# State-space weight tables made by GpSimd in the prompt attention, input weights by VectorE, output kernels during the scan

## The diff under test

SyncE's loads of B (`bt`) and C (`craw`) are issued before attention. VectorE computes the exponentials and angles before the first head, the gain after head 0 and the powers after head 1. GpSimd makes `bb` and all of `Y` behind them, in attention. TensorE transposes C, and ScalarE copies it to `cc`, in head 0. After attention VectorE makes both parts of each `Xn`, and ScalarE the copies to `Sj` and `Kst`. The diagonal term of the output kernels becomes a matrix product (`dd`). TensorE makes the output kernels behind the last input product instead of ahead of the first. Buffers get other addresses, which the diff below leaves out.

```diff
 def p_sp(e):                      # SyncE, ahead of attention
     ...
+    for i, n in enumerate(["c_re", "c_im"]):
+        for k in range(4):
+            for r in range(2):
+                e.dma_start(craw[:, i, k, r * 64:r * 64 + 64],
+                            a[n][0].rearrange("(gp r) c n -> r gp c n", r=2)[r, 8 * k:8 * k + 8]).then_inc(
+                    S("c_raw"), 16)
+    for i, n in enumerate(["b_re", "b_im"]):
+        e.dma_start(bt[:, i, :, :], a[n][0].rearrange("(gp r) n c -> (r n) gp c", r=2)).then_inc(
+            S("bt_in"), 16)

 def p_pool(e):                    # GpSimd, in attention
     ...
+    e.wait_ge(S("bt_in"), 32)
+    e.wait_ge(S("gain"), 1)
+    sh = [P, GP, GC]
+    kr, ki = (prm[:, i, :].unsqueeze(2).to_broadcast(sh) for i in (12, 13))
+    for (dst, x1, x2, op) in ((0, 0, 1, ALU.subtract), (1, 1, 0, ALU.add)):
+        own(nc.gpsimd.tensor_tensor(bb[:, dst], kr, bt[:, x1], ALU.mult))
+        own(nc.gpsimd.tensor_tensor(bbt[:, :, :], ki, bt[:, x2], ALU.mult))
+        ins = nc.gpsimd.tensor_tensor(bb[:, dst], bb[:, dst], bbt[:, :, :], op)
+        if dst == 0:
+            own(ins)
+    ins.then_inc(S("bb"), 1)
+    e.wait_ge(S("bb"), 1)
+    e.wait_ge(S("powers"), 1)
+    e.wait_ge(S("cc"), 2)
+    for i in range(2):
+        done = ("Y_re", "Y_im")[i]
+        for k in range(2):
+            gs = slice(GH * k, GH * k + GH)
+            sh = [P, GH, T + 1, GC]
+            pr, pi = (P9[:, :, x, gs].rearrange("p t g -> p g t").unsqueeze(3).to_broadcast(sh)
+                      for x in (0, 1))
+            cr, ci = (cc[:, x, gs, :].unsqueeze(2).to_broadcast(sh) for x in (0, 1))
+            y = Y[i][:, gs, :, :]
+            nc.gpsimd.tensor_tensor(y, (cr, ci)[i], pr, ALU.mult)
+            own(nc.gpsimd.tensor_tensor(ytmp[:, :, :, :], (ci, cr)[i], pi, ALU.mult))
+            nc.gpsimd.tensor_tensor(y, y, ytmp[:, :, :, :], (ALU.add, ALU.subtract)[i]).then_inc(S(done), 1)
+            e.wait_ge(S(done), k + 1)

 def p_pe(e):                      # TensorE, in attention
     ...
         turn(h)
+        if h == 0:
+            e.wait_ge(S("c_raw"), 256)
+            for i in range(2):
+                for k in range(4):
+                    mm = nc.tensor.transpose(ps[6 + i][:, k * P:k * P + P], craw[:, i, k, :], ident[:, :])
+                mm.then_inc(S("c_T"), 1)
         values(h)

 def p_dve(e):                     # VectorE, in attention
     prm_rows(e)
+    prm_exp(e, own)
+    prm_angle(e, own)
     ...
+        if h == 0:
+            prm_gain(e, own)
         if h == 1:
-            prm_exp(e, own)
-        if h == 2:
-            prm_angle(e, own)
-        if h == 3:
-            prm_gain(e, own)
-        if h == 4:
             prm_powers(e, own)

 def p_act(e):                     # ScalarE, in attention
     ...
+        if h == 0:
+            for i in range(2):
+                e.wait_ge(S("c_T"), i + 1)
+                nc.scalar.activation(cc[:, i], ps[6 + i][:, :].rearrange("p (g c) -> p g c", g=GP), ACT.Copy,
+                                     scale=(1.0, -1.0)[i]).then_inc(S("cc"), 1)

 def s_pe(e):                      # TensorE: the kernels behind inputs(NX - 1), no longer ahead of turn(0)
     ...
+            nc.tensor.matmul(acc[0:32, q * P:q * P + P], Kbd[:, 0, gp, :], Y[0][:, gp, 0:T, :], start=True,
+                             stop=False)
+            nc.tensor.matmul(acc[0:32, q * P:q * P + GC], dd[:, gp, :], eye16[:, :], start=False, stop=False,
+                             skip_group_check=True)
+            mm = nc.tensor.matmul(acc[0:32, q * P:q * P + P], Kbd[:, 1, gp, :], Y[1][:, gp, 0:T, :],
+                                  start=False, stop=True)

 def s_pool(e):                    # GpSimd: Y and Xn are gone
     ...
-    for k in range(2):
-        ...
-    for b in range(NX):
-        if b >= 2:
-            e.wait_ge(S("X_t"), b - 1)
-        x_part(e, own, nc.gpsimd, xtmp2, b, 1).then_inc(S("X_im"), 1)
     e.wait_ge(S("K_acc"), 8)
     e.wait_ge(S("k_out"), 32)
+    e.wait_ge(S("X_t"), NX)
+    e.wait_ge(S("s_acc"), NX)
     nc.gpsimd.memset(Hz[:, :, :, :, :], 0.0).then_inc(S("Hz0"), 1)

+def x_part(e, own, b):            # on VectorE alone
+    ...
+    nc.vector.tensor_tensor(xr_, pr, br, ALU.mult)
+    nc.vector.tensor_tensor(xtmp[:, :, :, :], pi, bi, ALU.mult)
+    nc.vector.tensor_tensor(xi_, pr, bi, ALU.mult)
+    own(nc.vector.tensor_tensor(xtmp2[:, :, :, :], pi, br, ALU.mult))
+    nc.vector.tensor_tensor(xr_, xr_, xtmp[:, :, :, :], ALU.subtract).then_inc(S("X_re"), 1)
+    nc.vector.tensor_tensor(xi_, xi_, xtmp2[:, :, :, :], ALU.add).then_inc(S("X_im"), 1)

 def s_dve(e):                     # VectorE
     ...
+    e.wait_ge(S("Y_re"), 2)
     e.wait_ge(S("Y_im"), 2)
+    e.wait_ge(S("eye16"), 1)
+    dsh = [32, GP, 32]
+    V.tensor_tensor(dd[:, :, :], ident[0:32, 0:32].unsqueeze(1).to_broadcast(dsh),
+                    d32[:, :].unsqueeze(2).to_broadcast(dsh), ALU.mult).then_inc(S("s_prm"), 1)
     for b in range(NX):
-        if 1 < b + 1 < NX:
-            xs(b + 1)
-        e.wait_ge(S("s_acc"), b + 1)
-        V.tensor_copy(Sj[:, :, :, 2 * b:2 * b + 2].rearrange("p j i q -> p q i j"),
-                      ps[b % 2][:, 0:4 * NJ].rearrange("p (q i j) -> p q i j", q=2, i=2)).then_inc(
-            S("S_ev"), 1)
+        x_part(e, own, b)
     e.wait_ge(S("S_ev"), NX)

 def s_act(e):                     # ScalarE
     ...
+    def state_inputs(b):
+        e.wait_ge(S("s_acc"), b + 1)
+        nc.scalar.activation(Sj[...], ps[b % 2][...], ACT.Copy).then_inc(S("S_ev"), 1)
     for b in range(NX):
         ...                       # XT[b % 2] <- ps[6 + b % 2]
+        if b:
+            state_inputs(b - 1)
+    state_inputs(NX - 1)
+    for b in range(8):
+        e.wait_ge(S("K_acc"), b + 1)
+        nc.scalar.activation(Kst[:, 4 * b:4 * b + 4, :], ps[4 + b % 2][0:32, :].rearrange(
+            "p (q w) -> p q w", q=4), ACT.Copy).then_inc(S("K_ev"), 1)
```

More of the change, by code:

```diff
@@ L698, in values @@
                     e.wait_ge(S("p_o"), h - 1)
+                else:
+                    e.wait_ge(S("cc"), h + 1)
                 for k in range(NT):
@@ L799, in program @@
         Sj = at("Sj", [P, NJ, 2, GP], W0 + 36864)
-        ytmp = [at(f"ytmp{i}", [P, GH, T + 1, GC], W0 + 36864 + 9216 * i) for i in range(2)]
-        expi = at("expi", [P, GP], W0 + 36864 + 8192, I32)
+        ytmp = at("ytmp", [P, GH, T + 1, GC], W0 + 36864)
+        bbt = at("bbt", [P, GP, GC], W0 + 119296)
+        dd = at("dd", [32, GP, 32], W0 + 115200)
+        expi = at("expi", [P, GP], R0 + 61056, I32)
+        expw = at("expw", [P, 3, GP], R0 + 60672)
         Z = at("Z", [P, G, NJ], W0 + 36864)
         Hz = at("Hz", [P, GP, 2, 2, NJ], W0 + 55296)
-        craw = at("craw", [P, 2, 4, P], W0 + 55296)
+        craw = at("craw", [P, 2, 4, P], W0 + 36864)
         Kst = at("Kst", [32, GP, T * GC], W0 + 59392)
@@ L808, in program @@
         U = at("U", [P, G, NJ], W0 + 92160)
[L809 to L812, removed]
+        Xn = [at(f"Xn{i}", [P, 2, 2, T, GC], W0 + 55296 + 2048 * i) for i in range(2)]
+        XT = [at(f"XT{i}", [P, 4, P], W0 + 87552 + 2048 * i) for i in range(2)]
+        xtmp = at("xtmp", [P, 2, T, GC], W0 + 121344)
+        xtmp2 = at("xtmp2", [P, 2, T, GC], W0 + 119296)
         wbd = at("wbd", [P, 8, 2, P], W0 + 110592)
@@ L815, in program @@
         Hst = at("Hst", [P, NCH + 1, 2, GP], R0 + 16384)
-        bb = at("bb", [P, 2, GP, GC], R0 + 33280)
-        bt = at("bt", [P, 2, GP, GC], R0 + 37376)
-        cc = at("cc", [P, 2, GP, GC], R0 + 41472)
+        bb = at("bb", [P, 2, GP, GC], W0 + 111104)
+        bt = at("bt", [P, 2, GP, GC], W0 + 40960)
+        cc = at("cc", [P, 2, GP, GC], W0 + 115200)
         Mb = [at(f"Mb{i}", [P, 8, P], R0 + 33280 + 4096 * i) for i in range(3)]
@@ L857, in s_sp @@
                         "b (gp r) n -> (b gp) (r n)", r=2)).then_inc(S("prm_in"), 16)
[L858 to L866, removed]
             for s in range(T):
@@ L876, in s_sp @@
             e.wait_ge(S("k_out"), 32)
-            e.wait_ge(S("X_re"), NX)
-            e.wait_ge(S("X_im"), NX)
             def z_store(q):
@@ L989, in s_pe @@
                 inputs(b)
+            e.wait_ge(S("Y_re"), 2)
+            e.wait_ge(S("Y_im"), 2)
+            for b in range(8):
+                if b >= 2:
+                    e.wait_ge(S("K_ev"), b - 1)
+                for q in range(4):
+                    gp = 4 * b + q
+                    acc = ps[4 + b % 2]
+                    nc.tensor.matmul(acc[0:32, q * P:q * P + P], Kbd[:, 0, gp, :], Y[0][:, gp, 0:T, :], start=True,
[4 more added lines that the diff above has]
+                                          start=False, stop=True)
+                mm.then_inc(S("K_acc"), 1)
             e.wait_ge(S("Hz"), 3)
@@ L1041, in s_pool @@
             nc.gpsimd.memset(Kbd[:, :, :, :], 0.0).then_inc(S("Kbd0"), 1)
-            e.wait_ge(S("s_prm"), 1)
-            e.wait_ge(S("cc"), 1)
```

(40 more changed lines are left out.)

## What the kernel has to compute

```python
def _s5(u, h0, a_re, a_im, log_dt, b_re, b_im, c_re, c_im, d_skip, w_glu, b_glu):
    ...
    dt = jnp.exp(log_dt.astype(f32))[:, None]
    mag = jnp.exp(a_re * dt)
    lam_re, lam_im = mag * jnp.cos(a_im * dt), mag * jnp.sin(a_im * dt)
    ...
    bb_re = k_re[..., None] * b_re - k_im[..., None] * b_im
    bb_im = k_re[..., None] * b_im + k_im[..., None] * b_re
    bu_re = jnp.einsum('blgc,gpc->blgp', u, bb_re)
    bu_im = jnp.einsum('blgc,gpc->blgp', u, bb_im)
    ...
    _, _, h_re, h_im = lax.associative_scan(combine, (ar, ai, bu_re, bu_im), axis=1)
    ...
    y = (jnp.einsum('gcp,blgp->blgc', c_re.astype(f32), h_re)
         - jnp.einsum('gcp,blgp->blgc', c_im.astype(f32), h_im)
         + d_skip.astype(f32) * u)
    z = jax.nn.gelu(y)
    ...
```

## Where the time went without the edit

| | |
|---|---|
| median of 3 runs | 3576.78 us (3575.56 to 3580.83) |
| profiled execution, own time | 3586.2 us |
| its span | 3584.5 us |
| mean granted clock of TensorE | 0.912 |
| busy: TensorE | 3131.6 us, 87% |
| busy: VectorE | 1427.8 us, 40% |
| busy: ScalarE | 826.1 us, 23% |
| busy: GpSimd | 363.5 us, 10% |

### One profiled run, no edit

One profiled execution on the slowest core, in us unless ns is written; L12 is line 12 of the kernel. 1 busy time (PEld: TensorE's weight loads), 2 busy tenths in 40 slices (PEclk: granted clock), 3 DMA queues, 4 the chain that ended last, 5 costly groups with the idle time before them and its releaser, 6 DMA issues.

```text
span 3584.5 us, 41057 instructions
## 1 busy us (share of the span) xinstructions
PE 3131.6 (87%) x16617; PEld 2355.2 (66%) x16617; DVE 1427.8 (40%) x2271; ACT 826.1 (23%) x1181; POOL 363.5 (10%) x314
## 2 busy tenths in 40 slices
PE   5899999782537799888959999999999999999986
PEld 2566666441436455547847888888888888888865
DVE  2522112155551333334463433333444333334458
ACT  1311111130112432331143222221222222212220
POOL 1100000104400201102011000000000000000020
PEclk8999999765657898989979999999999999999998
DMA  8766667404015598874332222222222222232252
GB/s 307 212 201 197 196 197 231 115 1 46 21 26 168 199 333 313 300 294 137 95 118 65 82 83 83 83 76 92 83 83 83 83 83 83 75 91 83 82 165 70
DMA packets 239905, 477.95 MB, mean 133 GB/s; under 512 B 47619, under 2 KB 58099, under 8 KB 237979
## 3 DMA queue, kind: packets, MB, share of 16 engines
q1 hardware_dynamic: 230532, 439.83, 39.1%
q0 software_dynamic: 9184, 35.49, 3.3%
HBM read 453.87 MB, written 21.37 MB: 133 GB/s over the span
## 4 chain that ended last, share of the span: by engine, by line
PE 79%; DVE 9%; DMA 4%; ACT 3%; issue 2%; POOL 2%; SPq 1%; DVEq 0%; ACTq 0%; POOLq 0%
PE ps L294 9%; PE ps L296 9%; PE ps L295 9%; PE ps L299 8%; PE ps L301 8%; PE ps L300 8%; PE ps L303 4%; PE ps L304 4%; PE ps L1542 2%; PE ps L1476 2%; PE ps L1494 2%; PE ps L572 2%; PE ps L1527 1%; DMA adr<-in_w_ada 1%; PE ps L1011 1%
## 5 line engine op out<-in xcount | busy, mean ns | idle before, releaser
L266 DVE TENSOR_TENSOR wlo<-raw,whi 128x1024 fp32r<-128x1024 f32 x344 | 431.6, 1257 | 969.9 <-ACT whi L261 969.9
L261 ACT ACTIVATE whi<-raw 128x1024 fp32r<-128x1024 f32 x344 | 362.9, 1056 | 1247.2 <-PE ps L304 1189.2
L294 PE MATMUL ps<-xhi,whi 128*128 128x512 f32 x1408 | 554.6, 394 | 13.7 <-DVE kT L2412 4.5
L296 PE MATMUL ps<-xhi,wlo 128*128 128x512 f32 x1408 | 549.1, 390 | 0.0
L295 PE MATMUL ps<-xlo,whi 128*128 128x512 f32 x1408 | 549.0, 390 | 0.0
L299 PE MATMUL ps<-whi,rhi 128*128 128x512 f32 x960 | 376.5, 392 | 15.7 <-DVE rsm L2214 14.1
L301 PE MATMUL ps<-wlo,rhi 128*128 128x512 f32 x960 | 374.4, 390 | 0.0
L300 PE MATMUL ps<-whi,rlo 128*128 128x512 f32 x960 | 374.3, 390 | 0.0
L294 PEld LDWEIGHTS ps<-xhi,whi 128*128 128x128 f32 x1408 | 265.0, 188 | 93.5 <-issue 37.4
L296 PEld LDWEIGHTS ps<-xhi,wlo 128*128 128x128 f32 x1408 | 265.0, 188 | 56.1
L295 PEld LDWEIGHTS ps<-xlo,whi 128*128 128x128 f32 x1408 | 265.1, 188 | 53.6
(11 more groups left out here) (497 smaller groups left out, 3842.2 us busy)
## 6 DMA issues: line engine op xcount, KB each, us to landing
adr<-in_w_ada SPq DMA_DIRECT2D x159, 512.0 KB, 5.9
pg<-in_cache_k SPq DMA_DIRECT2D x128, 512.0 KB, 6.1
pg<-in_cache_v SPq DMA_DIRECT2D x128, 512.0 KB, 5.0
raw<-in_w_up SPq DMA_DIRECT2D x128, 512.0 KB, 3.7
raw<-in_w_down SPq DMA_DIRECT2D x128, 512.0 KB, 3.7
raw<-in_w_in SPq DMA_DIRECT2D x64, 512.0 KB, 5.7
raw<-in_w_ada SPq DMA_DIRECT2D x33, 512.0 KB, 7.0
raw<-in_w_o SPq DMA_DIRECT2D x32, 512.0 KB, 5.4
```

Of the source, the lines that this page charges most:

```text
L261: nc.scalar.activation(whi[gl % NW][:, :, :], raw[gl % NR][:, :, :], ACT.Copy).then_inc(S("w_hi"), 1)
L266: nc.vector.tensor_tensor(wlo[gl % NW][:, :, :], raw[gl % NR][:, :, :], whi[gl % NW][:, :, :].bitcast(F32), ALU.subtract).then_inc(S("w_lo ...
L294: nc.tensor.matmul(acc[:, :], hw[:, k2, n], hi[:, k, :], start=st, stop=False)
L296: mm = nc.tensor.matmul(acc[:, :], lw[:, k2, n], hi[:, k, :], start=False, stop=en)
```

## On the chip

Run time went down by 1.4%.

| | before | after |
|---|---|---|
| median of 4 runs each | 3578.81 us (3575.56 to 3593.04) | 3533.0 us (3529.93 to 3537.69) |
| ratio to before | | 0.9864, 95% interval 0.9845 to 0.9882 |
| profiled execution, own time | 3586.2 us | 3537.69 us |
| its span | 3584.5 us | 3535.6 us |
| mean granted clock of TensorE | 0.912 | 0.921 |

By the ratio the kernel is faster by about 49 us, by the two medians by 46. The forecast was 3,514 us, and its range ended at 3,534, one microsecond above the measured median.

The account below looks back on a forecast made before the run. The load of U was to bound the stretch between attention and scan: 27 + 45 = 72 us instead of 148, 76 less. With 13 given back in attention, 63 us saved gave 3,514 us, range 3,502 to 3,534.

Parts of the forecast that it names:

- Tables done by the end of attention: During attention: twelve GpSimd operations of 6.6 us, 79 us, smaller products about 10; tables end near 830 to 840.
- The load of U as the next bound: After attention: last issue comes 12.7 us after the first, lands 11.7 us later; about 27 us in all.
- The input steps: Before the scan: sixteen steps, six VectorE operations of 0.42 us, 2.7 us a step, about 39 us with two made ahead.
- Output kernels under the scan: The output kernels, about 17 us between attention and scan before, go under the 50 us scan.
- What attention gives back: In attention: C's transposes and copies 3 us, early loads 3 us, GpSimd slowing VectorE's maxima and scaling 7 us.
- The rival: In attention: VectorE operations double, GpSimd's take 9.0 us; 50 us growth plus 30 delay, about 3,585 us; chance slower 0.02.
- The sum: Whole kernel: 76 us off the stretch before the scan, less 13 given back, 63 us saved.

Follow-up runs that it names:

- the changed one on another chip: The changed kernel run again without any edit, on the chip of the next run: 3529.41 us, ratio 0.9846 to the kernel before.
- the case of 161.2 us: The changed kernel with the imaginary part of the input weights back on GpSimd: 3530.96 us, ratio 0.9839.
- that of 167.1 us: The changed kernel with the output kernels back ahead of the input steps: 3529.68 us, ratio 0.9846; its profiled execution took 3554.19 us.

## Looking back

### Why the prediction was right in direction and too hopeful in size

**The main cause.** The kernel got faster by 49 to 55 us because the stretch between the end of the prompt attention and the scan fell from 147.7 to 65.7 us. Of these 82 us, 53.9 lie ahead of the first turn: the load and turn of C, the output tables (41 us) and the output kernels (17 us) stood there, and now the load of U sets its time. The other 28.2 us lie in the sixteen input steps, whose pitch fell from 4.33 to 2.33 us. The kernel did not get faster by 82 us because attention grew from 132.6 to 156.0 us. GpSimd's table operations run there, and VectorE's scaling of the probabilities stands still beside them. In two of eight heads three scalings of 0.35 to 0.49 us lasted 4.3 to 5.1 us each. All scalings together took 26.3 us more, and TensorE waits for them. With the table operations left out attention was back at 136.2 us.

**Tables done by the end of attention: right, with the operations mis-sized.** The tables were to be made during attention and to end about when it does. The forecast took 6.6 us for each GpSimd operation, 79 us for twelve, from a row in which VectorE worked beside it on Y. In attention they took 4.30, 4.36 and 5.07 us, 54.9 us in all, and were done at 805.7 us, 56.5 us before attention ended. Nothing waited for them.

**The load of U as the next bound: right.** Forecast was 27 us after attention; TensorE's first turn came 27.9 us after the last copy began, and TensorE stood 22.8 us waiting for U. With the tables left out of attention the stretch was 67.1 us, much the same.

**The input steps: right that they would shrink, wrong in why.** The forecast of 2.7 us a step by six VectorE operations in a row was near the 2.33 us found; from U's landing to the scan took 37.8 us where 45 were allowed. But making both parts on VectorE was worth nothing: with the imaginary part back on GpSimd and the copies of the products left on ScalarE the kernel took 3530.96 us against 3529.41. What was left of the change at this place is ScalarE's copies. Before, each step's copy to `Sj` stood in VectorE's queue between its parts of `Xn` and waited for TensorE's products. One step in the trace of the kernel before, VectorE's rows and then TensorE's:

```profile
924.64 0.65 DVE L1236 COPY Sj<-ps 128x288 f32<-128x288 f32 x1 [2.38 <-PE ps L980]
925.14 0.66 DVE L1075 TENSOR_TENSOR Xn<-PR,bb 128x256 f32<-128x256 f32 x1
925.73 0.41 DVE L1076 TENSOR_TENSOR xtmp<-PR,bb 128x256 f32<-128x256 f32 x1
926.17 0.42 DVE L1077 TENSOR_TENSOR Xn<-Xn,xtmp 128x256 f32<-128x256 f32 x1
928.97 0.65 DVE L1236 COPY Sj<-ps 128x288 f32<-128x288 f32 x1 [2.38 <-PE ps L980]
```

```profile
926.65 1.11 PE L968 MATMUL ps<-ident,Xn 128*128 128x128 f32 x4 [2.06 <-DVE Xn L1077]
927.70 1.23 PE L980 MATMUL ps<-U,XT 128*64 128x72 f32 x16
```

Copy, part, turn and products follow one another, each waiting for the one before, in a loop of 4.33 us. VectorE waited 32.9 us for these products in fifteen of the steps. The rows show the loop, and the run with the other half undone leaves ScalarE's copies as its cure; a kernel with the copies alone put back on VectorE was not run.

**Output kernels under the scan: right in the trace, unsure in its worth.** The stretch from the scan to the first outputs stayed at 62.6 us (978.9 to 1041.5 before, 927.9 to 990.5 after), so they hide there. Put back ahead of the input steps they took 32.6 us in the profile, not the 17 us that the forecast read from before, and the stretch was 14.0 us longer, but the ratio to the kernel before was 0.9846 for that kernel and for the changed one on another chip. So no time saved by this part of the change is shown.

**What attention gives back: the step that failed.** The forecast said that GpSimd's traffic would slow VectorE's maxima and scaling, took 7 us for it and 6 for C's turns and the early loads, 13 in all. Attention grew by 23.4 us. Its start, counted from TensorE's products ahead of the K store, came 18.7 us after them before and 20.1 and 20.5 in the two profiles after, 1.4 to 1.8 later. The maxima did not slow at all, 300 and 491 ns before and after. The scaling was not slowed but stopped. With the twelve table operations left out attention took 136.2 us and the kernel 3502.3 us, so 19.8 us are theirs, where the forecast had 7, and 3.6 come from the rest of the move. With the same operations kept and the scaling done in the form that also sums, it took 142.7 us and the kernel 3512.9 us. With each operation split in two, the longest scaling halved to 2.65 us, attention took 146.4 us and the kernel 3521.8 us.

The Trainium skill, "SBUF — State Buffer", section "Who interferes with whom", says that an operation of VectorE in a two-port mode and one of GpSimd exclude each other: whoever starts first keeps the shared ports for its whole instruction. It counts the plain multiply by a scalar among those that can use such a mode, but not its form that writes its accumulator, and says that a reduction never contends. The traces agree: scalings of 5.07 us beside a GpSimd operation of 5.03, none over 0.75 us in the summing form, and reductions at 491 ns throughout. The reductions here read PSUM, so a reduction that reads SBUF beside GpSimd was not seen.

**The rival.** The rival said that VectorE's operations double in attention and GpSimd's take 9.0 us each, which costs 50 us there and 30 behind. It had the right place and half the mechanism. Six of VectorE's 32 scalings took about ten times as long and its maxima did not change, and GpSimd's operations took 4.30 to 5.11 us each. So attention grew by 23.4 us and nothing was delayed behind it. The tables were done in 55 us and met the scalings of two heads only.

**The sum.** By the changed kernel's two profiles: 82.0 and 83.2 us off the stretch, 23.4 and 23.4 back in attention, 2.1 and 3.4 back behind the scan, 7.7 and 1.1 ahead of the first scores. That is 48.8 and 55.3 us where 63 were forecast, 76 off the stretch and 13 given back. The forecast of the stretch was short by 6, and that of attention, with the 3 us for its start counted in, by 10.4. The two errors have opposite signs, and what is left of the miss in the first profile, 9.8 us, lies ahead of attention and behind the scan. That the time came out just inside the range is in part luck.

### What to carry to other kernels

Before work is moved to GpSimd beside a busy pipeline, look at which VectorE instructions in that pipeline read and write SBUF in a fast form (here 512 elements in 0.49 us, against 0.75 in the form that also sums). Here each of them that met a GpSimd instruction waited until it ended, so an estimate of the price is at most the number of such meetings times GpSimd's instruction length. Six meetings of 4.3 to 5.1 us cost attention 19.8 us. With GpSimd's instructions halved it was 10.2 us, and with the slower form of the scaling 6.5 us. When a step that two engines share shrinks, undo one half at a time before crediting either: here the half that looked like the point was worth nothing.

### What the runs showed of the hardware

- A blocked VectorE instruction counts as busy. In the changed kernel VectorE's scaling group read 38.7 us busy with 1.1 us idle ahead of it. The sign is that the duration does not follow the size: 5.07 us for 256 elements, 4.33 for 512.
- GpSimd loses little from the meetings: 4.30 to 4.42 us for a product of 2304 elements beside a blocked or an idle VectorE alike, but 6.5 to 9.0 us before, when VectorE ran products with two operands in SBUF. Such VectorE products also suffer: 0.42 us for 256 elements alone, 0.70 to 0.84 us on average with the imaginary part of the input weights on GpSimd beside them. The same section of the Trainium skill's "SBUF — State Buffer" says that two SBUF inputs on VectorE contend with a GpSimd instruction that reads SBUF, and these rows agree.
- The small diagonal product placed between the two products of an output kernel is dear. One pair of groups took 0.44 us before the change (96 matmul records in 10.67 us, four to a pair) and 0.72 us with it, both at the full clock of 2.4 GHz. In the profile with the output kernels ahead it was 1.21 us at 1.2 GHz.
- With the same instructions up to the end of attention, attention took 156.0 us twice, 161.2 us once and 167.1 us once. In the case of 161.2 us the scalings stood still as in the first two, but the mean granted clock was 0.61 instead of 0.64. In that of 167.1 us a seventh scaling stood still (3.68 us for 128 elements), and the clock was 0.59. Differences of some 10 us in attention between single profiles can so come without any edit.
